# Skipping the empty expert slots in a two-network kernel's mixture of experts

## What was changed

An unfilled slot now holds 2,048 in place of row 0, and a filled one the token's number plus 512 for its second choice. The gathers get that number with 512 taken off where it is 512 or more, and a bound of 511, so that a row over the bound isn't fetched. The store moves from ScalarE to GpSimd: an indirect scatter to row (512 x choice + token) of a table of 1,024 rows, with a bound of 1,023. Since this table is in token order, the end loads it with eight plain transfers that SyncE issues once all stores are done; the buffers of the third and fourth tile are other ones, so the wait of GpSimd for all weights and their last use no longer stands before them. Early in the kernel 1,024 rows are cleared instead of 3,200.

```diff
 YB = 32
+EMPTY = 4 * S
...
-    k.y_rows = k.dram("expert_rows", (YB * P, D))
+    k.y_rows = k.dram("expert_rows", (2 * S, D))
...
-        pool.dma_start(k.y_rows[7 * P:8 * P, :], zero).then_inc(out, 16)
-        for n in range(8, YB, 8):
-            to = k.y_rows[n * P:(n + 8) * P, :].rearrange("(n p) c -> p n c", p=P)
-            pool.dma_start(to, across(zero, 8)).then_inc(out, 16)
-        pool.wait_ge(out, 16 * (YB // 8))
+        to = k.y_rows.rearrange("(n p) c -> p n c", p=P)
+        pool.dma_start(to, across(zero, 2 * NT)).then_inc(out, 16)
+        pool.wait_ge(out, 16)
...
-        dve.memset(zeros, 0).then_inc(s.zeroed, 1)
-        dve.tensor_copy(tok_i, tokf)
+        dve.tensor_scalar(empty, slot_iota[:, 0:NB], 0.0, float(EMPTY), ALU.mult, ALU.add).then_inc(s.zeroed, 1)
+        for j in range(2):
+            dve.tensor_scalar(pick_f[:, 4 * j:4 * j + 4], tokf, float(S * j - 1), None, ALU.add)
...
+        dve.tensor_copy(pick_i, pick_f)
...
-                    tok_i[:, t:t + 1], None).then_inc(s.scattered, 16)
+                    pick_i[:, 4 * j + t:4 * j + t + 1], None).then_inc(s.scattered, 16)
...
-        pool.wait_ge(s.h_saved, 80)
+        pool.tensor_scalar(second, idx, float(S), float(-S), ALU.is_ge, ALU.mult)
+        pool.drain()
+        pool.tensor_tensor(row_of, idx, second, ALU.add)
+        pool.drain()
+        pool.wait_ge(s.h_saved, 64)
...
-                at = idx[:, b:b + 1]
+                at = row_of[:, b:b + 1]
...
             pool.indirect_dma_start(xg, None, h_rows, bass.IndirectOffsetOnAxis(
-                ap=at.bitcast(U32), axis=0)).then_inc(s.x_in, 16)
+                ap=at.bitcast(U32), axis=0), bounds_check=S - 1, oob_is_err=False).then_inc(s.x_in, 16)
+
+        def save(i):
+
+            pool.wait_ge(s.y_kept, 2 * i + 4)
+            if isinstance(i, int):
+                at = idx[:, i:i + 1]
+            else:
+                pool.tensor_copy(idxcol[:, 1:2], idx[:, bass.ds(i, 1)])
+                pool.drain()
+                at = idxcol[:, 1:2]
+            pool.indirect_dma_start(y_rows, bass.IndirectOffsetOnAxis(ap=at.bitcast(U32), axis=0),
+                                    ys, None, bounds_check=2 * S - 1, oob_is_err=False).then_inc(s.y_saved, 16)
...
         gather(2)
+        save(0)
         with pool.Fori(3, n) as b:
             pool.wait_ge(s.x_turned, 2 * b)
             gather(b)
+            save(b - 2)
+        save(n - 2)
+        pool.wait_ge(s.y_saved, 16 * end)
+        pool.sem_inc(s.all_saved, 1)
         loaded = pool.value_load(counts_i[0:1, 3:4], min_val=64, max_val=32 * 17)
         for phase in range(3):
             for turn in range(2):
                 pool.wait_ge(landed[phase][turn], loaded)
-        pool.wait_ge(s.used_a, 2 * n)
-        pool.wait_ge(s.y_saved, 16 * end)
-        pool.sem_inc(s.all_saved, 1)
...
-        def save(i):
-            act.wait_ge(s.y_kept, 2 * i + 4)
-            act.dma_start(y_rows[bass.ds(i * P, P), :] if not isinstance(i, int) else y_rows[i * P:(i + 1) * P, :], ys)\
-               .then_inc(s.y_saved, 16)
...
-                save(i - 1)
...
-    pairs = [W[:, 4096:6144], W[:, 6144:8192], raw[:, 0, 0, :], raw[:, 0, 1, :]]
-    y1, y2 = [p[:, 0:1024] for p in pairs], [p[:, 1024:2048] for p in pairs]
+    pairs = [W[:, 4096:6144], W[:, 6144:8192], W[:, 13056:15104]]
+    y1, y2 = [p[:, 0:1024] for p in pairs] + [k.rows[:, 0, :]], [p[:, 1024:2048] for p in pairs] + [k.rows[:, 2, :]]
...
-    def end_gpsimd(pool):
-        pool.wait_ge(s.late_ready, 1)
-        for t in range(NT):
-            for j, y in ((0, y1), (1, y2)):
-                pool.indirect_dma_start(y[t], None, y_rows, bass.IndirectOffsetOnAxis(
-                    ap=dest_i[:, 4 * j + t:4 * j + t + 1].bitcast(U32), axis=0)).then_inc(found[t], 16)
...
     def end_sync(sp):
+        sp.wait_ge(s.all_saved, 1)
+        for t in range(NT):
+            for j, y in ((0, y1), (1, y2)):
+                at = S * j + P * t
+                sp.dma_start(y[t], y_rows[at:at + P, :]).then_inc(found[t], 16)
```

More of the change, by code:

```diff
@@ L2306, in moe_stages @@
     destf = room(8)
-    dest_i, place_i = room(8).bitcast(I32), room(8).bitcast(I32)
+    place_i = room(8).bitcast(I32)
     blk, placef = room(8), room(8)
-    tok_i = room(4).bitcast(I32)
+    pick_f, pick_i = room(8), room(8).bitcast(I32)
     cmpb = room(P)
     idx = room(NB).bitcast(I32)
+    row_of, second = room(NB).bitcast(I32), room(NB).bitcast(I32)
     idxcol = room(2).bitcast(I32)
-    zeros = room(NB).bitcast(I32)
+    empty = room(NB).bitcast(I32)
     row_number = room(2)[:, 0:1]
@@ L2330, in moe_stages @@
     midT = k.moe_h
-    h_rows = k.dram("h_rows", (S + 1, D))
+    h_rows = k.dram("h_rows", (S, D))
     slot_tok = k.dram("slot_tokens", (NB * P, 1), I32)
@@ L2373, in route_sync @@
             sp.wait_ge(normed, t + 1)
-            sp.dma_start(h_rows[1 + t * P:1 + (t + 1) * P, :], h[:, t, :]).then_inc(s.h_saved, 16)
-        sp.dma_start(h_rows[0:1, :], h[0:1, 0, :]).then_inc(s.h_saved, 16)
+            sp.dma_start(h_rows[t * P:(t + 1) * P, :], h[:, t, :]).then_inc(s.h_saved, 16)
         sp.wait_ge(s.zeroed, 1)
-        sp.dma_start(slot_tok.rearrange("(p n) o -> p (n o)", p=P), zeros).then_inc(s.zero_out, 16)
+        sp.dma_start(slot_tok.rearrange("(p n) o -> p (n o)", p=P), empty).then_inc(s.zero_out, 16)
     def logits(pe, t):
@@ L2689, in gather @@
             if isinstance(b, int):
-                at = idx[:, b:b + 1]
+                at = row_of[:, b:b + 1]
             else:
-                pool.tensor_copy(idxcol[:, 0:1], idx[:, bass.ds(b, 1)])
+                pool.tensor_copy(idxcol[:, 0:1], row_of[:, bass.ds(b, 1)])
                 pool.drain()
@@ L2946, in experts_vector @@
         body(end, last=True)
-    pairs = [W[:, 4096:6144], W[:, 6144:8192], raw[:, 0, 0, :], raw[:, 0, 1, :]]
-    y1, y2 = [p[:, 0:1024] for p in pairs], [p[:, 1024:2048] for p in pairs]
+    pairs = [W[:, 4096:6144], W[:, 6144:8192], W[:, 13056:15104]]
+    y1, y2 = [p[:, 0:1024] for p in pairs] + [k.rows[:, 0, :]], [p[:, 1024:2048] for p in pairs] + [k.rows[:, 2, :]]
     def late_tokens(dve):
         dve.tensor_scalar(edge[:, 0:1], counts_f[:, 1:2], float(P), None, ALU.mult)
-        dve.tensor_scalar(edge[:, 1:2], counts_f[:, 1:2], float(P), -1.0, ALU.mult, ALU.add)
         dve.drain()
         dve.tensor_scalar(late, destf, edge[:, 0:1], None, ALU.is_ge)
-        dve.tensor_scalar(destf, destf, edge[:, 1:2], None, ALU.min)
         dve.drain()
-        dve.tensor_copy(dest_i, destf).then_inc(s.late_ready, 1)
         dve.tensor_tensor(g_last, g1, late[:, 0:4], ALU.mult)
@@ L2978, in late_slots @@
         dve.wait_ge(s.last_slots, 1)
+        dve.tensor_scalar(edge[:, 1:2], lastf[:, 0:1], float(S), float(-S), ALU.is_ge, ALU.mult)
+        dve.drain()
+        dve.tensor_tensor(lastf[:, 0:1], lastf[:, 0:1], edge[:, 1:2], ALU.add)
+        dve.drain()
         for t in range(NT):
-            dve.tensor_scalar(first_block[:, t, :], slot_iota, float(1 + P * t), lastf[:, 0:1], ALU.add, ALU.is_equal)
+            dve.tensor_scalar(first_block[:, t, :], slot_iota, float(P * t), lastf[:, 0:1], ALU.add, ALU.is_equal)
         dve.drain()
@@ L3035, in moe_stages @@
                vector=experts_vector)
-    yield dict(sync=end_sync, gpsimd=end_gpsimd, scalar=end_scalar, vector=end_vector)
+    yield dict(sync=end_sync, scalar=end_scalar, vector=end_vector)
 def taps_stage(k):
```

## The program it belongs to

```python
def hierarchical_moe(h, rg_w, rg_b, re_w, re_b, w_gate, w_up, w_down):
    ...
    grp = jnp.argmax(group_logits, axis=-1).astype(jnp.int32)
    ...
    top_val, top_idx = lax.top_k(in_group, TOP_K)
    gate = p_grp * jax.nn.softmax(top_val, axis=-1)
    expert_id = grp[:, None] * EXPERTS_PER_GROUP + top_idx.astype(jnp.int32)
    ...
    xs = xt[slot_tok].reshape(n_blocks, MOE_BLOCK, D)

    def expert_block(args):
        xb, e = args
        a = xb @ w_gate[e]
        u = xb @ w_up[e]
        return (jax.nn.silu(a) * u) @ w_down[e]

    ys = lax.map(expert_block, (xs, block_expert)).reshape(n_slots, D)
    ys = ys * slot_gate[:, None].astype(ys.dtype)
    out = jnp.zeros((T, D), ys.dtype).at[slot_tok].add(ys)
```

## Where the time went without the edit

| | us |
|---|---|
| median of three runs (lowest, highest) | 2,195.48 (2,193.83, 2,196.23) |
| span of the profiled execution | 2,195.8 |
| TensorE busy | 2,018.4 (92%) |
| VectorE busy | 1,014.3 (46%) |
| ScalarE busy | 709.9 (32%) |
| GpSimd busy | 86.4 (4%) |

### One profiled run, no edit

The page is one execution under the profiler, slowest core; times in us unless marked ns, Lnnn a source line. Parts: engine busy times, 40 slices in busy tenths (PEclk is TensorE's granted clock), DMA queues, the critical chain, the costliest instruction groups (busy, mean ns, idle before and its releaser), DMA issues. The chain is left out here.

```text
span 2195.8 us, 27081 instructions
## 1 busy us (share of the span) xinstructions
PE 2018.4 (92%) x9747; PEld 1427.7 (65%) x9747; DVE 1014.3 (46%) x1706; ACT 709.9 (32%) x963; POOL 86.4 (4%) x181
## 2 busy tenths in 40 slices
PE   7989989999999999789999999999897999889995
PEld 5768668888888777578888887788452333333331
DVE  3543456555536555646555537788534111111114
ACT  3334424343322455614343323446311111111111
POOL 2000110000000000000000000000001000000001
PEclk9999999999999999889999999999998999999998
DMA  8223027542322422204242322421045999999996
GB/s 227 65 72 112 20 77 262 170 115 77 123 84 62 127 72 68 82 20 129 80 117 87 115 77 58 126 77 39 20 151 199 379 389 387 360 380 395 395 401 249
DMA packets 218108, 353.83 MB, mean 161 GB/s; under 512 B 12117, under 2 KB 174237, under 8 KB 196378
## 3 DMA queue, kind: packets, MB, share of 16 engines
q1 hardware_dynamic: 205418, 308.92, 40.9%
q0 software_dynamic: 10144, 34.67, 4.6%
q10 hardware_dynamic: 2448, 8.91, 1.0%
HBM read 326.21 MB, written 28.88 MB: 162 GB/s over the span
## 5 line engine op out<-in xcount | busy, mean ns | idle before, releaser
L1037 PE MATMUL PS<-XS,split 128*128 128x512 f32 (+1 forms) x2304 | 482.3, 372 | 3.6 <-DVE XS L154 3.1
L1037 PEld LDWEIGHTS PS<-XS,split 128*128 128x128 f32 x2304 | 406.7, 189 | 79.0 <-DVE XS L154 3.6
L154 DVE TENSOR_TENSOR split<-ring,split 128x2048 fp32r<-128x2048 f32 x110 | 251.7, 2290 | 276.6 <-ACT split L149 276.5
L2747 PE MATMUL PS<-moe_raw,moe_x 128*64 128x512 f32 x1152 | 277.5, 634 | 44.1 <-ACTq L2845 43.4
L149 ACT CAST split<-ring 128x2048 fp32r<-128x2048 f32 x110 | 209.5, 1905 | 198.5 <-PE PS L1073 110.9
L2747 PEld LDWEIGHTS PS<-moe_raw,moe_x 128*64 128x64 f32 x1152 | 85.0, 146 | 217.7 <-issue 163.4
L2918 DVE TENSOR_TENSOR XT<-PS,W 64x512 f32<-64x512 f32 x36 | 25.0, 694 | 296.5 <-ACT W L2851 296.5
L1073 PE MATMUL PS<-split,XS 128*128 128x512 f32 x672 | 152.6, 390 | 0.0
L1073 PEld LDWEIGHTS PS<-split,XS 128*128 128x128 f32 x672 | 126.2, 188 | 26.1
L2772 PE MATMUL PS<-moe_raw,moe_h 128*64 128x512 f32 x576 | 130.7, 596 | 0.6 <-issue 0.6
L2851 ACT ACTIVATE W<-PS 64x512 f32<-64x512 f32 x36 | 21.2, 588 | 289.6 <-PE PS L2747 185.8
(11 more groups left out here) (441 smaller groups left out, 2414.6 us busy)
## 6 DMA issues: line engine op xcount, KB each, us to landing
moe_raw<-in_expert_w_gate SPq DMA_DIRECT2D x56, 1024.0 KB, 9.3
moe_raw<-in_expert_w_up SPq DMA_DIRECT2D x56, 1024.0 KB, 11.8
moe_raw<-in_expert_w_down SPq DMA_DIRECT2D x56, 1024.0 KB, 10.4
ring<-in_w_up SPq DMA_DIRECT2D x88, 512.0 KB, 5.2
ring<-in_w_down SPq DMA_DIRECT2D x44, 512.0 KB, 4.1
expert_rows<-rows POOLq DMA_DIRECT2D x3, 4096.0 KB, 26.2
ring<-in_w_in SPq DMA_DIRECT2D x24, 512.0 KB, 5.3
expert_rows<-W ACTq DMA_DIRECT2D x17, 512.0 KB, 9.3
```

What stands on the lines that cost most here:

```text
L154: return dve.tensor_tensor(lo, raw, hi.bitcast(F32), ALU.subtract)
L1037: mm = pe.matmul(PS[:, b + q, rows], w[:, c, q, :], x_half(k, high)[:, c, rows], start=(c == 0 and m == 0), stop=(c == KC - 1 and m == 2))
L2747: mm = pe.matmul(PS[64 * side:64 * side + 64, t, :], xT[:, at, 64 * t:64 * t + 64], raw[:, BUFFER[t], 2 * phase + side, 512 * c:512 * c + ...
```

## Expected

The DMA engines were taken to set the expert loop's pace in most places. 18 us from rows no longer moved plus 5 us at the end gave 2,173 us, 8 times in 10 between 2,156 and 2,189.

## Measured

Change in run time: -1.1%.

| | before | after |
|---|---|---|
| median, us | 2,195.86 (4 runs, 2,193.83 to 2,197.34) | 2,172.51 (4 runs, 2,167.00 to 2,176.08) |
| span of the profiled execution, us | 2,195.8 | 2,174.3 |
| expert loop in the traces, us | 431.1 | 406.6 |
| from there to the end, us | 61.0 | 59.4 |

The ratio is 0.989, with a 95% interval of 0.9874 to 0.9906: 23.3 us less between the medians. The expert loop is taken here from where TensorE turns the input of the second block to where it turns that of the last. The profile after is of the slowest of its four executions, 2,176.08 us; it enters the loop 4.6 us later than the one before, at 1,708.3 in place of 1,703.7. The code ahead of the loop is nearly the same in all eleven kernels profiled for this study, and they enter it between 1,699.6 and 1,711.7 us: one profile is one execution, so differences of a few us are judged by medians of several.

A forecast was written before the change was run, and what follows sets the result against it.

The forecast's parts named there:

- leaving out 56% of both row transfers: Expert loop: dropping 56% of the loop's gathers and stores frees 2.6 + 2.2 = 4.8% of the DMA engines.
- 24 us of DMA: Expert loop: engine time freed, 4.4% of 546 us, after the remaining scatter gives back 0.4.
- three quarters: 18 us: Expert loop: share of the freed 24 us counted as gain, since it buys nothing where TensorE is full.
- the places where TensorE is full: Expert loop, as around 1,920 us: TensorE is never idle in one stretch, so freed DMA time buys nothing there.
- plain loads in place of gathers: Kernel end: loads behind the weights take about 10.5 us, VectorE finishes near 2,175 instead of 2,180.2: 5 us.
- the 2,171 of the forecast's first sentence: Expert loop: 28 experts' weights stream from about 1,710 us to 2,171 us.
- A skipped row still occupies the engines as long as a fetched one: Indirect transfers: part of the strongest way to a slower kernel, about 2,206 us; slower had chance 0.06.
- stores behind gathers on GpSimd: Loop: 17 stores each hold back the output buffer by 0.94 us, 16 us; about 2,206 us, slower 0.06.

## Review

### Why the time was right and the reason was not

**The measured outcome and its main cause.** The kernel went from 2,195.9 to 2,172.5 us, as forecast (2,173), but the forecast put 18 of 23 us down to rows no longer moved, so the match is in part luck. About half of the gain, 11.8 us, comes from two side effects of the change that move as many bytes as before: the empty slots no longer all fetch the same row of DRAM, and the stores are no longer on ScalarE's queue but on GpSimd's, behind the gathers, where they also start later. The old kernel with these two alone took 2,183.9 us (ratio to before 0.9944, 0.9924 to 0.9963); with distinct rows alone 2,190.0 against 2,196.5, with the stores moved alone 2,187.5. Of the rest, about 5 us come from the new end and about 6 from the skipping.

**The step that failed: leaving out 56% of both row transfers frees "24 us of DMA", of which "three quarters: 18 us" count.** The 24 us of engine time did go: the two row queues took 45.7 us of the expert loop before and 21.1 after. But with the change complete except that every row is fetched and stored, the kernel took 2,178.9 us, so the skipping itself is worth 6 us in place of 18 (by the 95% intervals of both kernels' ratios to the old one, 0 to 13). In that run the DMA engines were busy for 1.00 of the loop's 411.0 us; with the skipping it is 0.97 of 406.6. Most of the engine time that the skipped rows freed (in the profiles, some 13 of 20 us) turned into idle time of the engines. Of the two, only the skipped stores pay: with the gathers alone fetching every row the changed kernel took 2,170.7 us, with the stores alone writing every row 2,178.7. The match of the saved 24 us with a loop 24.5 us shorter was a coincidence of two different sums. Three quarters isn't wrong as a rate for rows as such: with no row moved at all the changed kernel took 2,150.6 us, 28.3 less than with all of them, for 38.8 us of engine time. It is wrong for the rows that the change skips.

**Where the loop can gain at all** was only half seen; the forecast took off a quarter for the places where TensorE is full. Eight of the 16 blocks take 23.2 us, whatever is done to the DMA: TensorE fills them. The other eight wait for weights, and took 244.4 us before, 224.6 with the two side effects, 220.0 after. With no rows at all they take 200.6, so weights alone still hold them 1.9 us a block above 23.2.

**The end: plain loads in place of gathers, "5 us".** About right. (The weights had all landed at 2,160.9 us, and not at the 2,171 of the forecast's first sentence, which enters no sum.) The old kernel with both side effects and the changed kernel without skipping have the same loop (411.2 and 411.0 us), and differ by 2,183.9 - 2,178.9 = 5.0 us, though the intervals of their ratios overlap. The traces give 3 to 4: from the last turned block to the end of the span the four profiles with the old end took 60.7 to 64.3 us, the seven with the new 56.8 to 60.6. VectorE's sums begin 0.3 us after its last copy's start, where they used to wait for gathers that were let go only when all weights had landed; now the eight passes, 1.36 us apart, themselves set the end.

**"A skipped row still occupies the engines as long as a fetched one"**, the forecast's way to a slower kernel, is not so: with every row skipped the queue's 4,608 packets took 0.7% of the loop, 9 ns each. Nor did stores behind gathers on GpSimd cost anything: moving them there made the kernel faster.

**What stays open.** Why the stores are cheaper on GpSimd's queue was not isolated. Before, gathers, stores and weights were on three queues (q0, q10, q1), after on two; in the profile of the old kernel with only this changed the rows' engine time fell by 2 us, the weights' own by 5 and the idle time of the engines by 4, and the loop by 11.5. But the move also put the stores later: ScalarE issued a store 3.8 us after the gather ahead of it, GpSimd 8.2 us after it in the mean. Whether the queue or the later start pays wasn't tried. The Trainium skill, "DMA: Bandwidth & Descriptors", section "SWDGE vs HWDGE vs iDMA", says that a DMA engine takes its queues in turn, GpSimd's and the others' being different ones; by that the weights would share an engine with one other queue in place of two. No run here shows the turns themselves. And the skipping is worth less than it could be: with fixed lists that skip just half of the rows the kernel took 2,162.7 and 2,161.0 us, whether the skipped ones were spread or in the upper half of each lane, but 2,172.5 with the real lists, which skip 54%. The real lists differ in that the number of rows they move varies from block to block and that these lie anywhere in the table, where the fixed lists name the same 64 rows each time; which of the two costs 10 us wasn't tried.

### What to carry to other kernels

When a change alters how data is moved as well as how much, run it once with the amount put back: here that kept 17 of the 23 us. Look for what a filler index does before skipping it (all empty slots pointing at one row cost about 6 us here), and ask whether stores beside the transfers on the critical path need a queue of their own, and whether they have to start at once. Engine time saved on DMA is worth what the waiting stages give up, so split a loop into its blocks, and see which of them wait.

### What was not expected of the hardware

- An indirect transfer with its bound exceeded still makes a packet per row, but one of about 9 ns: with every row skipped, the queue's 4,608 packets took 0.7% of 16 engines in 387.3 us.
- Moving the same 16.8 MB of rows by one queue in place of two, with the stores some 4 us later, made a loop of 431 us 11.5 us shorter in the profiles, and the kernel 9.0 by the medians (2,196.5 to 2,187.5). Fetching distinct rows in place of one and the same made the kernel 6.5 us faster by itself (2,196.5 to 2,190.0); on top of the moved stores the medians show 3.7 (2,187.5 to 2,183.9), within the noise.
- TensorE gains twice when weights come earlier: its busy time in the loop fell from 392.6 to 382.2 us with the same matmuls, while its mean granted clock rose from 0.94 to 0.98 of 2.4 GHz; the other 14.1 us of the loop's gain are less waiting. In the block before the change in which it waited 6.0 us for weights, the next 16 matmuls took 6.09 us and the 16 after them 3.65; from 1,880 to 1,888 us, around them, the mean granted clock was 0.62.
